# Key and value features of the next head pair in a decoder layer: banks, slots and order of the fill work

**Profiler page.** How to read it: one execution, slowest core, us unless ns; L and a number is a source line. 1 busy time by engine, 2 the same in 40 slices (tenths; PEclk the granted TensorE clock), 3 DMA queues, 4 the chain that set the end, 5 groups by cost and what they waited for, 6 DMA issues and landing times. The chain is left out here.

```text
span 1246.7 us, 29679 instructions; the slowest of 8 cores (1227.2 to 1246.7 us)
## 1 busy us (share of the span) xinstructions
PE 1057.1 (85%) x11208; PEld 801.1 (64%) x11208; DVE 613.8 (49%) x977; ACT 501.1 (40%) x780; POOL 258.2 (21%) x689
## 2 busy tenths in 40 slices
PE   4999999996988898787988878798678698987996
PEld 3877777775875666565665656566456476765774
DVE  2211454553462635454363545435544357548886
ACT  3211243344534233443433333341443355555764
POOL 1000000000044443444344244434230100000000
PEclk9998999998898989898999989899888698998998
DMA  8512121101341021212102121210656267648991
GB/s 180 162 36 67 38 68 52 51 17 36 101 106 36 15 55 23 55 19 49 21 16 55 24 55 19 49 21 17 201 161 226 96 214 255 223 159 255 321 335 68
DMA packets 147785, 123.34 MB, mean 99 GB/s; under 512 B 71216, under 2 KB 120128, under 8 KB 147648
## 3 DMA queue, kind: packets, MB, share of 16 engines
q1 hardware_dynamic: 142656, 104.22, 29.6%
q10 hardware_dynamic: 2880, 10.49, 2.9%
q0 software_dynamic: 2112, 6.75, 2.2%
HBM read 114.61 MB, written 6.83 MB: 97 GB/s over the span
## 5 line engine op out<-in xcount | busy, mean ns | idle before, releaser
L253 PE MATMUL PS<-x_high,high 128*128 128x512 f32 (+2 forms) x544 | 218.8, 402 | 9.0 <-DVE sigmoid_decay L1523 7.6
L254 PE MATMUL PS<-x_low,high 128*128 128x512 f32 (+2 forms) x544 | 202.2, 372 | 0.0
L255 PE MATMUL PS<-x_high,low 128*128 128x512 f32 (+2 forms) x544 | 201.8, 371 | 0.0
L240 DVE TENSOR_TENSOR low<-raw,high 128x1024 fp32r<-128x1024 f32 x75 | 92.2, 1231 | 157.1 <-ACT high L234 156.8
L234 ACT CAST high<-raw 128x1024 fp32r<-128x1024 f32 x75 | 78.5, 1048 | 144.3 <-DMA raw<-in_w_in 73.7
L253 PEld LDWEIGHTS PS<-x_high,high 128*128 128x128 f32 x544 | 106.0, 195 | 35.6 <-issue 14.7
L1808 POOL TENSOR_TENSOR substitution_term<-blocks_inverted,blocks 64x15 f32<-64x15 f32 (+7 forms) x240 | 81.7, 341 | 214.3 <-DMA blocks<-maps_out 181.9
L240 DVE TENSOR_TENSOR low<-late_raw,high 128x1024 fp32r<-128x1024 f32 (+1 forms) x91 | 107.7, 1195 | 34.7 <-ACT high L234 31.5
L255 PEld LDWEIGHTS PS<-x_high,low 128*128 128x128 f32 x544 | 105.9, 195 | 18.1
L254 PEld LDWEIGHTS PS<-x_low,high 128*128 128x128 f32 x544 | 106.5, 196 | 11.7 <-issue 0.2
L234 ACT CAST high<-late_raw 128x1024 fp32r<-128x1024 f32 (+1 forms) x91 | 93.0, 1030 | 48.2 <-PE PS L255 47.9
(11 more groups left out here) (289 smaller groups left out, 1954.1 us busy)
## 6 DMA issues: line engine op xcount, KB each, us to landing
raw<-in_w_in SPq DMA_DIRECT2D x55, 512.0 KB, 4.3
late_raw<-in_w_ffn_in SPq DMA_DIRECT2D x31, 512.0 KB, 7.7
late_raw<-in_w_ffn_out SPq DMA_DIRECT2D x16, 512.0 KB, 8.2
late_raw<-in_w_ckv SPq DMA_DIRECT2D x14, 512.0 KB, 6.3
raw<-in_w_in ACTq DMA_DIRECT2D x12, 512.0 KB, 4.2
more_raw<-in_w_ffn_in SPq DMA_DIRECT2D x9, 512.0 KB, 6.6
raw<-in_xT SPq DMA_DIRECT2D x8, 512.0 KB, 8.4
maps_out<-update_maps SPq DMA_DIRECT2D x32, 128.0 KB, 2.6
```

What stands on the lines that cost most here:

```text
L240: self.nc.vector.tensor_tensor(low, self.view(self.raw, n % self.R, shape), high, ALU.subtract).then_inc(self.lo_out, 1)
L253: mm(out, left[0], right[0], start=start, stop=False)
L254: mm(out, left[0], right[1], start=False, stop=False)
L255: return mm(out, left[1], right[0], start=False, stop=stop)
```

**Old kernel.**

| | us |
|---|---|
| median of 3 runs | 1254.87 (1248.88 to 1256.05) |
| the profiled execution | 1248.45 |
| its span on the slowest core (core 5) | 1246.7 |
| spans of the 8 cores | 1227.2 to 1246.7 |
| PE busy | 1057.1 (85%) |
| DVE busy | 613.8 (49%) |
| ACT busy | 501.1 (40%) |
| POOL busy | 258.2 (21%) |
| mean granted TensorE clock, core 5 | 0.929 of full |

**Computes.**

```python
rw_cols = rw_cols + shift_mu * (token_shift(rw_cols) - rw_cols)
rw_r, rw_k, rw_v, rw_wd, rw_ad, rw_gd = split(rw_cols)
decay = exp(-exp(-softplus(-(w0 + tanh(rw_wd) @ w2)) - 0.5))
a_ic = sigmoid(a0 + rw_ad @ a2)
kk = rw_k * k_k;  kk = kk / max(sqrt(sum(kk**2, per head)), 1e-12)
k_h = rw_k * (1 + (a_ic - 1) * k_a)
# per token:  state = state*w + (state a) b^T + v k^T,  a = -kk, b = kk*a_ic;  y = state r
```

**Modification.** Products. The keys and values of the next pair are made by halves of the tokens: key half 0 in bank 0, key half 1 in bank 1, value half 0 in bank 0, value half 1 in bank 1, one half per group, eight units per group in slots 0 and 2 to 8 of each nine. The low-rank and norm products go to the chain's banks, one half per group, between `solve` and `carries` (`beside_chain`), and `join16` of the next group waits until they are read (`wait_beside_chain`). The first low-rank half of a pair is made one group earlier, in the last group of the pair before it.

Features. ACT's and DVE's steps get new slots; the last of a pair (second value half, receptance features) move to slots 0 and 1 of the next pair. The values get a buffer of their own for the shifted copy (`vprev`). The late work starts two slots later (AFTER_LAST). On SP, the value weights are loaded in the other of the two iterations of a pair, ahead of that iteration's `gather`. Ahead of the loop, the halves of pair 0's products and the first low-rank half of pair 1 are placed anew, and V of pair 1 is no longer converted there.

The diff, cut: semaphores counted anew (`inverse_ready`, `keyed`), unchanged bodies and the buffer's use in `mix` and `scale_prev` are left out.

```diff
+        AFTER_LAST = 2
...
+        vprev = sb("values_prev", [P, S])
...
                     if i + 1 < PAIRS:
                         split.load(sp, at["K", i + 1])
-                        split.load(sp, at["V", i + 1])
                     elif i + 1 == PAIRS:
-                        load_late(0, 2)
+                        load_late(0, 1)
                     else:
                         load_late(2, 4)
                         sp.wait_ge(feat_ready, 2 * PAIRS)
                         sp.dma_start(mem[:, :, :], d["mem"][0].rearrange("(t p) n -> p t n", p=P)).then_inc(mem_in, 16)
+                elif i + 1 < PAIRS:
+                    split.load(sp, at["V", i + 1])
+                elif i + 1 == PAIRS:
+                    load_late(1, 2)
...
+            def lora_half(i, half):
+
+
+                if half:
                     pe.wait_ge(sig_ready, 4 * i + 2)
+                elif i >= 2:
+                    pe.wait_ge(up_in[i % 2], 32 * (i // 2))
                 for which in range(2):
                     rows = slice(LORA * which, LORA * which + LORA)
-                    mm(PS[:, F_BANK[which], :], up[rows, i % 2, :], lora[rows, halves(half)], start=True,
+                    mm(PS[:, CHAIN + which, :], up[rows, i % 2, :], lora[rows, halves(half)], start=True,
                        stop=True).then_inc(lora_mm, 1)
 
             def project_unit(kind, i, u):
...
                 n, half, k = at[kind, i], u // KT, u % KT
                 if u == 0:
                     split.ready(pe, n)
-                if k == 0 and kind == "K":
-                    pe.wait_ge(sig_ready, 4 * i + half + 3)
+                if k == 0 and kind == "K" and i:
+                    pe.wait_ge(feat_ready, 2 * i - 1 + half)
                 if k == 0 and kind == "V":
-                    pe.wait_ge(clamped, 2 * i + half + 1)
+                    pe.wait_ge(k_mixed, 2 * i + half + 1)
                 wh, wl = split.parts(n)
                 last = product(nc, PS[:, F_BANK[half], :], (wh[:, k], wl[:, k]),
                                (xh[:, k, halves(half)], xl[:, k, halves(half)]), k == 0, k == KT - 1)
                 if k == KT - 1:
                     last.then_inc((half_mm, split.used)[half], 1)
-            def norm_unit(i, half):
-
+            def norm_half(i, half):
+
+                pe.wait_ge(k_squared, 2 * i + half + 1)
                 if half == 0:
-                    pe.wait_ge(k_squared, 2 * i + 2)
-                mm(PS[:, F_BANK[half], :], m.c(C_HSUM), dirn[:, halves(half)], start=True, stop=True).then_inc(ksum_mm, 1)
+                    pe.wait_ge(sig_ready, 4 * i + 4)
+                else:
+                    pe.wait_ge(clamped, 2 * i + 1)
+                mm(PS[:, CHAIN, :], m.c(C_HSUM), dirn[:, halves(half)], start=True, stop=True).then_inc(ksum_mm, 1)
+
+            def beside_chain(n):
+
+                i, g = (n + 1) // G + 1, (n + 1) % G
+                if i == PAIRS or g == G - 1 and i + 1 == PAIRS:
+                    return
+                if n >= 0:
+                    pe.wait_ge(qw_out, n + 1)
+                if g == G - 1:
+                    lora_half(i + 1, 0)
+                elif g == 0:
+                    lora_half(i, 1)
+                else:
+                    norm_half(i, g - 1)
+
+            def wait_beside_chain(n):
+
+                i, g = n // G + 1, n % G
+                if i == PAIRS or g == G - 1 and i + 1 == PAIRS:
+                    return
+                if g in (0, G - 1):
+                    pe.wait_ge(sig_ready, 4 * i + 4 + 2 * (g == G - 1))
+                else:
+                    pe.wait_ge(clamped, 2 * i + g)
...
-            K_SLOTS = (5, 5, 5, 6, 6, 6, 7, 7, 8, 8, 9, 9, 10, 10, 11, 11)
-            V_SLOTS = tuple(range(17, 29)) + (30, 31, 32, 34)
+            UNIT_SLOTS = (0, 2, 3, 4, 5, 6, 7, 8)
 
             def fill(i, slot):
 
                 if i == PAIRS:
+                    slot -= AFTER_LAST
                     if slot in LATE_SLOT:
                         late_product(*LATE[LATE_SLOT.index(slot)])
                     elif slot in (28, 31):
                         turn_memory((slot - 28) // 3)
                     return
-                if slot in (1, 3):
-                    lora_units(i, slot // 2)
-                elif slot in K_SLOTS:
-                    for u, at_slot in enumerate(K_SLOTS):
-                        if at_slot == slot:
-                            project_unit("K", i, u)
-                elif slot == 15:
-                    for half in range(2):
-                        norm_unit(i, half)
-                elif slot in V_SLOTS:
-                    project_unit("V", i, V_SLOTS.index(slot))
+                quarter, at_slot = slot // SLOTS, slot % SLOTS
+                if at_slot in UNIT_SLOTS:
+                    project_unit("KV"[quarter // 2], i, KT * (quarter % 2) + UNIT_SLOTS.index(at_slot))
...
+                wait_beside_chain(n)
...
-                fill_slot(5)
                 if back:
                     news_of_values(n)
+                fill_slot(5)
                 fill_slot(6)
+                if front:
+                    beside_chain(n)
                 if back:
                     carries(n)
                     news_of_updates(n)
...
             for u in range(2 * KT):
+                if u % KT == 0:
+                    lora_half(0, u // KT)
                 project_unit("K", 0, u)
             receptance(0)
-            for half in range(2):
-                norm_unit(0, half)
-            for i in range(1, 4):
+            norm_half(0, 0)
+            receptance(1)
+            norm_half(0, 1)
+            for i in range(2, 4):
                 receptance(i)
+            pe.wait_ge(clamped, 2)
             update_maps(0, FIRST_BANK)
             for u in range(2 * KT):
                 project_unit("V", 0, u)
             for i in range(4, PAIRS):
                 receptance(i)
             pe.wait_ge(r_mixed, PAIRS)
+            pe.wait_ge(bm_out, 1)
+            lora_half(1, 0)
...
-                act.wait_ge(feat_ready, 2 * i)
+                if i:
+                    act.wait_ge(dirn_ready, 2 * i - 1 + half)
+                    act.wait_ge(keyed, 2 * i - 1 + half)
                 for which, (dst, name) in enumerate(((sig, "w0"), (rate, "a0"))):
                     act.wait_ge(lora_mm, 4 * i + 2 * half + which + 1)
-                    a.activation(dst[:, halves(half)], PS[:, F_BANK[which], :], ACT.Sigmoid,
+                    a.activation(dst[:, halves(half)], PS[:, CHAIN + which, :], ACT.Sigmoid,
                                  bias=m.col(name, i)).then_inc(sig_ready, 1)
...
+                if slot == 0 and i >= 2:
+                    scale_prev("V", i - 1, 1)
                 if i == PAIRS:
-                    late_step(slot)
-                elif slot == 0:
+                    if slot >= AFTER_LAST:
+                        late_step(slot - AFTER_LAST)
+                elif slot == 6:
+                    decay_and_rate(i, 1)
+                elif slot == 8:
+                    a.preload_act_table_set("natural_log_exp_and_others")
+                elif slot == 9:
+                    scale_prev("K", i, 0)
+                elif slot in (10, 14):
+                    running_decay(i, slot // 14)
+                elif slot in (11, 21):
+                    square_keys(i, slot // 21)
+                elif slot in (12, 17):
+                    inverse_decay(i, slot // 17)
+                elif slot == 13:
+                    split.hi(act, at["V", i])
+                elif slot in (16, 25):
+                    inverse_norm(i, slot // 25)
+                elif slot == 18:
+                    scale_prev("K", i, 1)
+                elif slot == 24:
+                    split.hi(act, at[("K", i + 1) if i + 1 < PAIRS else LATE[0]])
+                elif slot == 27:
+                    scale_prev("V", i, 0)
+                elif slot == 28 and i + 1 < PAIRS:
                     a.preload_act_table_set("sigmoid_and_others")
-                elif slot in (2, 4):
-                    decay_and_rate(i, slot // 4)
-                elif slot == 3:
-                    split.hi(act, at[("K", i + 1) if i + 1 < PAIRS else LATE[0]])
-                elif slot == 5:
-                    a.preload_act_table_set("natural_log_exp_and_others")
-                elif slot in (6, 9):
-                    running_decay(i, (slot - 6) // 3)
-                elif slot in (8, 12):
-                    scale_prev("K", i, (slot - 8) // 4)
-                elif slot in (11, 13):
-                    inverse_decay(i, (slot - 11) // 2)
-                elif slot in (10, 14):
-                    square_keys(i, (slot - 10) // 4)
-                elif slot in (17, 18):
-                    inverse_norm(i, slot - 17)
-                elif slot == 20:
-                    split.hi(act, at[("V", i + 1) if i + 1 < PAIRS else LATE[1]])
-                elif slot in (25, 35):
```

(45 more changed lines are left out.)

53 lines of the change are left out of this document (17 added, 36 removed).

**Estimate beforehand.** PE's own work plus its waits bound the kernel. Groups 0 to 26 -54.5, start -6.5 and tail -4 gave -65 us: profiled 1248.45 to 1183.5, plus 6.4 for the median, 1190 us; range 1163 to 1207, chance 0.71.

**After the run.** The kernel now needs 5.0% less time.

The changed kernel takes 1187.61 us (median of 4 runs, 1183.16 to 1191.26) against 1253.61 us of the kernel before (4 runs, 1248.88 to 1256.05): 66 us less by the two medians. The ratio on record is 0.950, 95% interval 0.946 to 0.954; by it the gain is 62 us. The profiled execution took 1183.16 us, its span is 1181.4 us on core 5, the same core as before. Some executions of a program on all eight cores are disturbed on one die and longer by some per cent; every ratio here leaves them out, and medians are given only where it matters.

The account below looks back on a forecast made before the run.

Parts of the forecast that it names:

- The pair: Four groups, stretches 0 to 3 by group number mod 4: 59.2 us of floors plus 3.8 of waits, 63.0 us.
- The floor: PE's time by stretch before the new waits: 14.2, 15.0, 14.45 and 15.5 us, together 59.2.
- token waits: Slot 1, now without a unit, leaves about 0.25 us of ACT's token copies showing in each stretch.
- Wait (a): Stretch 0 to 1: PE waits for `joined` behind DVE and ACT work after the first norm product, 1.5 us.
- (b): Stretch 1 to 2: the same wait with only `key_direction`, and a K conversion ahead of it, 0.3 us.
- (c): Slot 1: DVE work ahead of `joined` makes `turn_32` wait about 0.4 us, in four stretches 1.5 us.
- (d): Stretch 2 to 3: rate and key work of slots 34 and 35 costs 0.3 us, receptance features in slot 0 add 0.2.
- Rival 1: Clock still falls once or twice a pair behind waits (a), (c), about 3 us a pair: 1211 us, chance 0.12.
- Rival 2: GpSimd and its transfers become the bound, inverses come late, 3 us per half pair show: 1211 us, chance 0.07.
- Rivals 3 and 4: 3: chain of `joined`, inverse and copies sets stretches, about 1250, 0.05; 4: DVE's queue delays `joined` at four boundaries, 1300, 0.05.
- The start: Before the first `join16`: about 9.5 us from key maps at 370.3, `join16` at 380; -7.5, +1 for norm halves, net -6.5.
- The tail: Late weights: third lands 11.7 us into group 27, and the two-slot shift puts chain work ahead of the last; together -4 us.

Follow-up runs that it names:

- E3: Changed kernel with each low-rank and norm product beside the chain made twice for pairs 1 to 7: ratio 0.975 to the kernel before.
- e4: Changed kernel with the eight units of a group bunched in slots 5 to 8, two in each: ratio 0.980 to the kernel before.
- e7: Changed kernel with the unit of slot 6 moved to slot 1 in every group: ratio 0.942 to the kernel before.
- e5: Changed kernel with K and V of the next pair again loaded in one SP iteration: ratio 1.017 to the kernel before.
- e9: Changed kernel with first-half B, A and decayed B one slot later, slot 6's unit in slot 1, two late loads before scatter 14: 1159.57 us, ratio 0.928.
- E1: Changed kernel with the second value half and receptance features made in slot 35 again: ratio 0.964 to the kernel before.
- e10: Kernel before with only the last value mix and receptance features moved on DVE from slot 35 to slot 0 of the next pair: ratio 1.0045.
- e6: Kernel before with only the next pair's K load issued one SP iteration sooner: ratio 0.981, 22 to 23 us less.
- e2: Changed kernel with first-half B, A and decayed B made one slot later each: ratio 0.943 to the kernel before.
- e11: Kernel e2 with the second half's key direction made three times in slot 26: ratio 0.953 to the kernel before.

**Why the prediction held, and where it missed.**

The forecast of 1190 us was 2.4 above the median, its -65 us within 1 of the -66. The mechanism held in the main: PE's own work bounds the pairs, and the waits of stretch 3 went. The closeness of the number is in part luck. By the medians of the cores the start and what follows the loop gave 4.6 us more than forecast and the tail 6.5 less, and within a pair a wait that did not come was made up for by a low clock that was not forecast. The medians sum to -62.2, the profiled core to -65.3.

| step | forecast | measured, core 5 | medians of the cores |
|---|---|---|---|
| before the first `join16` | -6.5 | -12.1 | -9.1 |
| groups 0 to 26 | -54.5 | -51.3 | -53.6 |
| groups 27 to 30 | -4 | +1.1 | +2.5 |
| what follows | 0 | -3.0 | -2.0 |

- **The pair, 63.0 us.** By the medians of the stretches 14.40 + 17.51 + 14.98 + 15.86 = 62.75. The floor from units of 0.90 and 0.70 us and the recurrence of stretch 2 held: less the idle sums, 0.43 + 1.90 + 0.69 + 0.41 = 3.43, and 0.9 of low clock that leaves 58.4; the floors without their four token waits of 0.25 were 58.2. E3 shows that this floor is PE's. The waits forecast, token waits with them, were 4.8.
- **Wait (a), 1.5 us:** 1.53, in all 56 stretches, built of the instructions named. **(b), 0.3:** 0.27.
- **(c) and (d), 2.0 us together:** did not come. `turn_32` waited once in 27 groups, and `grow16` not at all in stretch 3. By the written order the unit in slot 0 and those in slots 2 to 4 cover the DVE work of slots 35, 0 and 1. This step failed; the fallen clock, 0.9 us a pair, took part of its place.
- **Rival 1, at 0.12, was half true.** Its mechanism came: the clock falls behind (a), in 31 of 56. Its price did not: 3 us a pair were forecast, 0.9 measured (31 falls / 8 cores x 1.7 us / 7 pairs). My reason against it, that stretches with waits of 0.6 to 1.3 us stayed at 1.00, said nothing of 1.5. The Trainium skill, "TensorE: Matmul & The Clock Gate", "A second HAM failure mode: psum-queue depth-cycling", which tells of frequent small idles that make the clock swing, agrees with e4, where longest waits of 0.7 to 1.1 us at the median go with 85 falls in 216 stretches; in e7 the small ones are gone and the falls stay, so a single wait of 1.8 is enough.
- **Rival 2** did not come. A map's way did not grow (29.8 us against 31.9), and the inverses were ready 3 to 10 us ahead of their `join16` (core 5, groups 0 to 26); e5 shows how near it is in SP's order, and e9 in the length of the round.
- **Rivals 3 and 4** fell with e3 and with the waits above: DVE delays PE at one border by 1.5 us and at one by 0.3, not at four by 3.36.
- **The start, -6.5.** By the medians of the cores, from the first key maps to `join16` it was 18.8 us before and is 9.1 now, where 9.5 were counted; the step is right. What was wrong is where the count began: it put the key maps at 370.3, where the kernel before has them at 368.8 (core 5), and added 1 us for the norm halves. By the medians of the cores they start at 365.6 against 365.1, so 2 of these 2.5 us did not come. The -12.1 of core 5 is not all the change's: in the run before, this core was already 4.3 us later at its first low-rank product (303.6 against 299.3), ahead of which the change edits nothing.
- **The tail, -4, failed.** The third late weight was forecast 11.7 us into group 27 and came at 12.7 (before 12.4), on the core profiled, so the 0.7 us did not come. The shift by two slots cost instead of giving. Group 30 has slots 27 to 35, and the last late weight has moved from slot 25 to 27: on all eight cores its two products now stand in group 30, where there were none before. PE waits for this weight, and the two turns of the memory, which stood in group 30 before as well, follow behind it. Timeline rows of PE in group 30, before (from 956.3) and after (from 888.8), core 5:

```profile
959.02 1.09 PE L952 MATMUL PS<-const_sb,mem_in_window 128*128 128x128 f32 x8
965.44 1.75 PE L952 MATMUL PS<-const_sb,mem_in_window 128*128 128x128 f32 x8
...
891.52 0.74 PE L253 MATMUL PS<-high,attn_high 128*128 128x512 f32 x1 [2.05 <-DVE low L240]
899.09 1.06 PE L985 MATMUL PS<-const_sb,mem_in_window 128*128 128x128 f32 x8 [0.59 <-DVE attn_out L1661]
904.75 1.07 PE L985 MATMUL PS<-const_sb,mem_in_window 128*128 128x128 f32 x8 [0.96 <-ACT in_context_rate L1395]
```

Group 30 went from 13.1 to 18.4 us while groups 27 to 29 lost 4.2 together (core 5); by the medians of the cores it went from 12.9 to 15.5, and the three lost 0.6. No run tried another shift.
- **Re-dating.** The prediction laid all of the 3.36 us on the features in slots 34 and 35. E1 and e10 show it as a part that works only with the others: 17 us on top of them, nothing alone, since alone the freed time goes into the wait for K's load. With the 22 us of e6, which were measured in the old order and need not add, these are the parts that were tried. The even spread of the units over the groups and the move of the low-rank and norm products to the chain's banks were not tried alone, nor e6 and e10 together.

**What to carry to other kernels.**

Before you spread filler evenly, look at the one queue that feeds the slowest engine's round: here one load moved by one SP round decides between 5% faster and 1.7% slower. A long wait of the bounding engine has two prices, itself and the clock behind it, so the work ahead of the critical instruction in a helper's queue is the first thing to move, by one slot if that is enough. Removing one wait gains only when no other wait of the same stretch takes up the freed time, as the one for K's load did here, so test such a part alone and together.

**What the runs showed of the hardware.**

The granted clock follows PE's waits by degrees. With one wait in an otherwise dense stretch: 0.5 us, no fall behind it in 56 stretches (e2); 1.5 us, 31 of 56 (changed kernel), 34 (stretch 1 of e1) and 26 (e3); 1.8 us, 33 of 56 (e7); 1.9 us, 41 of 48 (stretch 3 of e1); 2.0 us, 42 of 56 (e11). Stretch 3 of the kernel before, with one of 3.3 us and 6.4 us of idle time in all, has a fall in 48 of 48. That is not all of it: stretch 0 of the kernel before has 2.8 us of idle time in pieces of at most 1.3 and never fell, while e4 has 2.1 to 2.6 us in smaller pieces and fell in 85 of 216. What tells these two apart was not tried.

What a fall costs goes by its low interval, which is short or twice as long. By the medians of stretches with and without one, a short one cost 0.8 us in e11, 1.0 in e1, 1.1 in the changed kernel and 1.3 in e7, a long one 1.9 in e11 and 2.4 to 2.6 in the others that had any; I had taken 1.7 to 3.5.
